# Writing the layer-norm output in bf16 for the transposes and putting off the fp32 update, in an eight-core decoder trunk

### What does this kernel compute?

```python
def trunk_layer(x, ...):                     # DEPTH = 4 layers, D_MODEL = 1024
    h = x @ w_in                             # u | v | q | k | v | gates
    y_a = sgu(u, layer_norm(gelu(v)), w_s, b_s)   # chunks of 128 positions
    y_b = swa(q, k, v, bias, mask, sinks)         # window of 128, 16 heads, 4 kv heads
    mix = (g_a * (y_a @ w_pa) + g_b * (y_b @ w_pb)) @ w_o
    x = layer_norm(DEEPNORM_ALPHA * x + mix, ln1_g, ln1_b)
    ffn = (jax.nn.silu(x @ w_gate) * (x @ w_up)) @ w_down     # D_FF = 2816
    x = layer_norm(DEEPNORM_ALPHA * x + ffn, ln2_g, ln2_b)
    return x, new_k, new_v, va
```

### Which lines change?

The second pass of ln_group writes its result as bf16 into one of two buffers (scr2k and the first half of tmpv) in place of x_tok; the transposes and the copy to xT follow at once, tile by tile, and the cast on ACT is left out. The update of x_tok in fp32 is computed by a second run of the same pass, kept in a list; one is taken off the list after every third ws_job (the gate, up, q, k, u products), and load_ln runs all that are left before it loads other scales. make_xT stays in use for the input of each group. In the last layer LN2 is as before.

```diff
--- before.py
+++ after.py
@@ -171,6 +171,7 @@
         lnst = sb("lnst", [128, 64], F32)
         mv2 = sb("mv2", [128, GT, 2], F32)
         xbf = scr2k[:, :].bitcast(BF16)
+        xbfs = [(xbf, "scr2k"), (tmpv[:, 0:512].bitcast(BF16), "tmpv")]
 
         uT = R1[:, 0:8 * T].rearrange("p (c t) -> p c t", c=8)
         va = R1[:, 8 * T:16 * T].rearrange("p (t f) -> p t f", t=GT)
@@ -420,7 +421,7 @@
             op(DVE, lambda h: h.bn_stats(out=lnst[:, 6:12], in_=src[:, 512:1024]), (xk(tl),) + kk, kk)
             op(DVE, lambda h: h.bn_aggr(out=mv2[:, tl, :], in_=lnst[:, 0:12]), kk, kk)
 
-        def ln_group(tls, eps):
+        def ln_group(tls, eps, want_xT=True):
             kk = ("lnst",)
             var = mv2[:, :, 1]
             vv, ti, tf, yy, tt = lnst[:, 16:23], lnst[:, 24:31], lnst[:, 32:39], lnst[:, 40:47], lnst[:, 48:55]
@@ -437,10 +438,38 @@
                 src = x_tok[:, tl, :]
                 op(DVE, lambda h, src=src, tl=tl: h.scalar_tensor_tensor(out=src, in0=src, scalar=mv2[:, tl, 0:1], in1=lnbuf[:, 0, :],
                                                                           op0=ALU.subtract, op1=ALU.mult), (xk(tl), "lnbuf") + kk, (xk(tl),))
-                op(DVE, lambda h, src=src, tl=tl: h.scalar_tensor_tensor(out=src, in0=src, scalar=lnst[:, 40 + tl:41 + tl], in1=lnbuf[:, 1, :],
-                                                                          op0=ALU.mult, op1=ALU.add), (xk(tl), "lnbuf") + kk, (xk(tl),))
+                if want_xT:
+                    i = xbi[0] % 2
+                    xbi[0] += 1
+                    xb, xkey = xbfs[i]
+                    op(DVE, lambda h, src=src, tl=tl, xb=xb: h.scalar_tensor_tensor(out=xb, in0=src, scalar=lnst[:, 40 + tl:41 + tl], in1=lnbuf[:, 1, :],
+                                                                                 op0=ALU.mult, op1=ALU.add), (xk(tl), "lnbuf") + kk, (xkey,))
+                    bank, bkey = nb()
+                    pe([lambda t, c=c, xb=xb: t.transpose(out=bank[:, c * 128:(c + 1) * 128], in_=xb[:, c * 128:(c + 1) * 128], identity=ident[:])
+                        for c in range(8)], (xkey, "c:ident"), (bkey,))
+                    copy(evac_eng(), xT[:, :, tl * 128:(tl + 1) * 128], bank[:, :].rearrange("p (c t) -> p c t", c=8), (bkey,), [K("xT", tl)])
+
+                def passB(src=src, tl=tl):
+                    op(DVE, lambda h: h.scalar_tensor_tensor(out=src, in0=src, scalar=lnst[:, 40 + tl:41 + tl], in1=lnbuf[:, 1, :],
+                                                              op0=ALU.mult, op1=ALU.add), (xk(tl), "lnbuf") + kk, (xk(tl),))
+                if want_xT:
+                    deferred.append(passB)
+                else:
+                    passB()
+
+        deferred = []
+        xbi = [0]
+
+        def run_deferred(n=1):
+            for _ in range(n):
+                if deferred:
+                    deferred.pop(0)()
+
+        def flush_deferred():
+            run_deferred(len(deferred))
 
         def load_ln(l, which):
+            flush_deferred()
             dma(spq, lnbuf[:, 0, :], lnp[l, 2 * which:2 * which + 1, :].partition_broadcast(128), writes=("lnbuf",))
             dma(spq, lnbuf[:, 1, :], lnp[l, 2 * which + 1:2 * which + 2, :].partition_broadcast(128), writes=("lnbuf",))
 
@@ -462,7 +491,12 @@
             bank, bkey = nf()
             pe([lambda t, kc=kc: t.matmul(bank[:, 0:ncol], lhsT=lhs_fn(kc), rhs=rhs(kc), start=(kc == 0), stop=(kc == 7))
                 for kc in range(8)], [slot_key] + list(rkeys), (bkey,))
+            wsj[0] += 1
+            if wsj[0] % 3 == 0:
+                run_deferred(1)
             return bank, bkey
+
+        wsj = [0]
 
         c_res = 1.0 / ALPHA
         eps_res = LN_EPS / (ALPHA * ALPHA)
@@ -927,9 +961,7 @@
                     ln_stats(tl)
                 for b_ in pl["wo"]:
                     ws.done(b_)
-                ln_group(active, eps_res)
-                for tl in active:
-                    make_xT(tl)
+                ln_group(active, eps_res, want_xT=True)
 
                 for bi, (gblk, ublk) in enumerate(pl["gu"]):
                     sg, su = ws.slot(gblk), ws.slot(ublk)
@@ -961,10 +993,10 @@
                                                                                          in1=x_tok[:, tl, hf * 512:(hf + 1) * 512], op0=ALU.mult, op1=ALU.add),
                            (bkey, xk(tl)), (xk(tl),))
                     ln_stats(tl)
-                ln_group(active, eps_res)
+                ln_group(active, eps_res, want_xT=(l < depth_run - 1))
                 for tl in active:
                     if l < depth_run - 1:
-                        make_xT(tl)
+                        pass
                     else:
                         t_ = gt(tl)
                         if t_ == SAMPLE_T:
```

### What did one profiled run look like?

How to read it: one execution, slowest core, us unless ns; L and a number is a source line. 1 busy time by engine, 2 the same in 40 slices (tenths; PEclk the granted TensorE clock), 3 DMA queues, 4 the chain that set the end, 5 groups by cost and what they waited for, 6 DMA issues and landing times.

```text
span 7685.2 us, 99350 instructions; the slowest of 8 cores (7670.3 to 7685.2 us)
## 1 busy us (share of the span) xinstructions
PE 5718.4 (74%) x33027; PEld 3137.2 (41%) x33416; DVE 3649.0 (47%) x7146; ACT 2561.3 (33%) x5017; POOL 637.1 (8%) x732
## 2 busy tenths in 40 slices
PE   4787787776677868877796887668866877596668
PEld 3354343343434444443443443334433443343344
DVE  3634635453374355347525633743474246425643
ACT  3512514232352154125314511531252135113510
POOL 0010010111001000100000010001001100110000
PEclk9798787888878988887897888779878987798779
DMA  4883493959426333722642373237214622542353
GB/s 92 126 119 41 57 120 50 126 77 133 76 38 93 52 45 41 108 34 34 88 55 45 39 102 72 45 48 107 44 31 65 95 34 42 86 63 35 54 83 53
DMA packets 778152, 527.55 MB, mean 69 GB/s; under 512 B 17809, under 2 KB 726546, under 8 KB 777266
## 3 DMA queue, kind: packets, MB, share of 16 engines
q0 software_dynamic: 749952, 429.96, 43.7%
q1 hardware_dynamic: 27698, 91.19, 4.2%
HBM read 937.90 MB, written 28.84 MB: 126 GB/s over the span
## 4 chain that ended last, share of the span: by engine, by line
PE 51%; DVE 21%; ACT 10%; issue 10%; DMA 5%; DVEq 1%; ACTq 0%; SPq 0%; POOL 0%; POOLq 0%
PE pf L463 31%; PE pf L957 9%; ACT R L607 4%; DVE R L590 3%; DVE stA L593 3%; PE pf L920 3%; DMA ring<-w_up 2%; DVE x_tok L438 2%; DVE x_tok L440 2%; ACT L607 2%; PE pf L549 2%; DVE tmpv L410 1%; PE pb L450 1%; PE pf L735 1%; ACT scr2k L302 1%
## 5 line engine op out<-in xcount | busy, mean ns | idle before, releaser
L463 PE MATMUL pf<-xT,ring 128*128 128x512 bf16 (+3 forms) x13460 | 2691.5, 357 | 141.3 <-DVE R L305 42.7
L463 PEld LDWEIGHTS pf<-xT,ring 128*128 128x128 bf16 x13744 | 1338.3, 101 | 1423.6 <-issue 369.2
L947 DVE TENSOR_TENSOR R<-pf,gtmp 128x512 bf16<-128x512 f32 (+1 forms) x484 | 293.5, 607 | 1218.4 <-PE pf L463 1176.2
L957 PE MATMUL pf<-R 128*128 128x512 bf16 x3183 | 699.1, 379 | 6.7 <-DVE R L947 3.0
L450 PE MATMUL pb<-ident,scr2k 128*128 128x128 bf16 x1216 | 153.8, 306 | 723.1 <-ACT scr2k L302 494.5
L943 ACT ACTIVATE gtmp<-pf 128x512 bf16<-128x512 f32 (+1 forms) x484 | 256.1, 529 | 1187.7 <-PE pf L463 1187.6
L302 ACT CAST scr2k<-x_tok 128x1024 bf16<-128x1024 f32 x152 | 159.0, 1046 | 1474.5 <-DVE x_tok L440 1058.5
L463 PE MATMUL pf<-R,ring 128*128 128x512 bf16 (+3 forms) x2784 | 578.9, 351 | 71.9 <-ACT gtmp L695 53.1
L607 ACT ACTIVATE R<-R,stA 128x256 bf16<-128x256 f32 x1120 | 568.6, 508 | 176.6 <-DVE stA L597 94.4
L264 POOL DMA_DIRECT2D ring<-w_in x264 | 231.0, 876 | 4674.3 <-PE pf L463 3486.0
L735 PE MATMUL pf<-ring,xT 128*128 128x256 bf16 x2368 | 365.6, 326 | 296.6 <-DVE R L305 171.6
(11 more groups left out here) (136 smaller groups left out, 5925.1 us busy)
## 6 DMA issues: line engine op xcount, KB each, us to landing
ring<-w_in POOLq DMA_DIRECT2D x264, 512.0 KB, 7.4
ring<-w_gate POOLq DMA_DIRECT2D x132, 512.0 KB, 8.1
ring<-w_up POOLq DMA_DIRECT2D x132, 512.0 KB, 10.0
R<-w_down POOLq DMA_DIRECT2D x24, 2816.0 KB, 23.9
lnbuf<-lnp SPq DMA_DIRECT2D x72, 512.0 KB
ring<-w_pa POOLq DMA_DIRECT2D x48, 512.0 KB, 8.2
ring<-w_pb POOLq DMA_DIRECT2D x48, 512.0 KB, 8.2
ring<-w_o POOLq DMA_DIRECT2D x48, 512.0 KB, 8.3
```

Of the source, the lines that this page charges most:

```text
L463: pe([lambda t, kc=kc: t.matmul(bank[:, 0:ncol], lhsT=lhs_fn(kc), rhs=rhs(kc), start=(kc == 0), stop=(kc == 7)) for kc in range(8)], [slot ...
L947: op(DVE, lambda h, bank2=bank2, gb_=gb_, seg=seg, n=n, c=c: h.tensor_tensor(out=hT[:, c, cols(seg)], in0=bank2[:, 0:n], in1=gtmp[:, gb_, ...
L957: pe([lambda t, kc=kc, tl=tl, hf=hf: t.matmul(bank[:, :], lhsT=hT[:, kc, tl * 128:(tl + 1) * 128], rhs=wdn[:, kc, hf * 512:(hf + 1) * 512] ...
```

### What were the times without the change?

| | before |
|---|---|
| times, us | 7703.42 and 7901.2 (median 7802.31) |
| profiled execution, time / span, us | 7686.26 / 7685.2 |
| mean granted clock of PE | 0.836 |
| busy: PE / DVE / ACT / POOL | 74% / 47% / 33% / 8% |
| chain that ended last: PE / DVE / ACT / issue / DMA | 51% / 21% / 10% / 10% / 5% |
| of it L438, L440 (the two passes of ln_group), L450 (transposes) | 2%, 2%, 1% |

### What was expected?

The prediction took the handovers between sublayers, where the matrix engine waits for vector passes and copies, as the bound: 75 us saved less 5 us for put-off updates, about 70 us from 7700; it stated 7640 us, range 7590 to 7775.

### Faster or slower?

Run time went down by 0.91%.

| | before | after |
|---|---|---|
| median of all times, us | 7704.77 (13 runs) | 7625.34 (14 runs) |
| ratio after / before, 95% interval | | 0.9909 (0.988 to 0.9937) |
| profiled execution, span of the slowest core, us | 7685.2 | 7620.4 |
| median span of the cores, die 0 / die 1, us | 7678.7 / 7674.5 | 7612.0 / 7609.1 |
| mean granted clock of PE | 0.836 | 0.839 |

The kernel is 0.9% faster.

What follows compares the result with a forecast made beforehand.

Steps and rivals of the forecast that it cites:

- What bounds the handover: From a layer norm's first pass to the next stage's first matmul: seven tiles of passes, three waits, last transposes, 25.7 us.
- the three waits: In a seven-tile handover, the vector engine waits for transposes and copies on three tiles, 2.05 us each.
- The sum of savings: Over 14 seven-tile handovers and seven shorter ones: 4 us per seven tiles on average, 75 us together.
- the seven short ones: First group's shorter handovers, 33 tiles together: saving taken in proportion to tiles, 33/7 x 4 us.
- The put-off updates: 131 fp32 updates, 168 us of vector work, run under the gate and q products; 5 us taken for them.
- The strongest counter-case: Put-off updates land in the attention stretch, all 168 us on the path: 7793 us; slower by over 2% given 0.05.

### Why was the prediction right?

**Main cause.** The kernel got 0.9% faster because 21 handovers (the stretch from the first pass of a layer norm to the end of its last transposes, in which PE mostly waits) became shorter by 65.8 us together (544.3 to 478.5 us), and the median spans of the two dies fell by 66.7 and 65.4 us. Before, DVE's copies of transposed tiles stood in its queue behind all fourteen passes of 1.28 us. The first of them kept a PSUM bank full, and with it the next transposes and the one staging buffer waited: PE stood 11.26 us, and after LN1 13.04 us of transposing lay behind the last pass. With only these copies moved to ACT, and nothing else changed, the handover of seven tiles fell from 31.15 and 27.84 us to 24.2 us. The change puts transposes and copy behind each tile's passes, and the fp32 update after the whole handover.

**What bounds the handover.** Predicted: DVE's passes, plus its wait and copy on three of seven tiles, plus the last transposes, 25.7 us after either layer norm. Measured: 25.2 to 25.5 us after LN1 and 25.3 us after LN2, from 31.15 and 27.84. A tile that ACT copies takes DVE 2.59 us, one that DVE copies 4.55 us, which is 1.96 us more where 2.05 was predicted. With all copies given to ACT in the changed kernel the three waits went and the handover was 19.8 to 20.6 us, the time 2.1% below the kernel before (ratio 0.9786, 0.9758 to 0.9814): the term is real, and the change left it in.

**The sum of savings.** Predicted 75 us: 56 for fourteen handovers of seven tiles, 19 for the seven short ones (three to six tiles) of the first group. Measured 61.8 and 4.0, so 65.8. The short ones were the mis-sized term. The saving was taken as proportional to the tiles, but before, the tail behind the passes shrinks with fewer tiles, while after, the waits come on every other tile from the first: with six tiles the handover fell from 25.3 to 22.7 us, with four it rose from 14.5 to 15.6, one with five rose from 17.1 to 18.2, and three tiles stayed at 11.0. For the long ones 4 us on average was close to 5.9 or 5.7 (eight) and 2.5 (six), 4.4 on average.

**The put-off updates.** Predicted 5 us for 131 of them, against 168 us if they all fell on the path. Between the handovers of the second and third group, 98 updates (125 us of work) added about 4 us, no more than the cores differ. They ran under the gate, up, q, k and v products; in two of the six layers that follow an LN2 the last one came among the attention's instructions, and those stretches kept their length. The strongest counter-case, all of them in the attention stretch on the path, did not happen. That it matters where they run was shown with the put-off taken away: with each update run right behind its tile's copy the handovers of seven tiles were 33 us, all 21 together 620.8 us, and the median span 7751 us against 7685 for the kernel before. The put-off is what makes this fused form pay.

**What the fusion itself is worth.** The bf16 output is no faster pass (1284 ns both ways). The kernel before with nothing changed but the copies moved to ACT gained as much as the change (ratio 0.99, 0.9871 to 0.9929), with the cast and both in-place passes kept. With nothing but a second staging buffer its median span came 53 us below before: the 11 us wait stays, but the tail behind the passes shrinks from 13.0 to 10.2 us. So a gain of this size needs no less arithmetic; the order of the queue is enough, and the buffer alone brings most of it. Both shorten the same tail, so the two savings cannot be added. The fusion is worth more once ACT takes the copies: ACT's cycle of cast, wait and copy, 3.21 us a tile, then sets the pace of the kernel before, and in the fused one DVE's passes do, 2.65 us a tile; the handovers are 81.6 us shorter in all (457.9 to 376.3), the median span 85 us (7611.8 to 7526.9, one chip). A rival stands untested: of the 3.21 us ACT is idle 1.25, so the kernel before with two buffers, copies on ACT and each cast placed ahead of the previous tile's copy might come as low without the fusion.

**Start and range.** The forecast began at 7700 us and its sum, 70 us less, gives 7630; the 7640 that it states is 10 us more, without a reason given. After measured 7625.34 us as the median of all times. The ratio 0.9909 is what 70 us of 7700 gives, but that it fits to the last digit is luck: its interval, 0.988 to 0.9937, is 49 to 92 us, the median spans fell by 66, and in the sum the short handovers were taken 15 us too high and the long ones 6 us too low. Shorter handovers do not come back whole: with the copies on ACT in the changed kernel 102 us less of handovers gave some 18 us back to waits for weight blocks in the first group. In the kernel before the same move took 86 us off the handovers and 73 off the span; where those 13 us went stays open.

### What carries over to other kernels?

Before taking work off an engine, read what stands ahead of its short instructions in its queue: a 0.69 us copy behind 18 us of passes it does not need can hold banks and buffers for the whole chain. Put such a copy behind the one pass that feeds it, or give it to the engine that is idle there; this alone was worth as much as the whole change here (ratios 0.99 and 0.9909). Work that nobody waits for (here the fp32 update) is nearly free under a product and costs its full length between the transposes of a handover (142 us for 110 passes here), so it must be moved behind them. And where few tiles share a weight block, look for the wait that is next: shorter handovers there ended partly in waits for the blocks.

### What did the runs show of the hardware?

- A pass of 128x1024 with two tensor inputs takes 1284 ns with fp32 and with bf16 output. The page VectorE: DVE Perf Modes of the Trainium skill, section "The perf-mode tier table", lists `tensor_tensor`, another instruction with two tensor inputs, at its base rate of 1x for fp32 in SBUF. The equal times here would fit a limit set by the fp32 inputs; no run with bf16 inputs shows it.
- During the handover PE's granted clock is 0.50 (its level of 1.2 GHz), and in the gate stage behind it 0.99 (2.4 GHz); before, on core 2, 0.50 and 0.98. The view of windows, core 1, after (us, busy of PE, PEld, DVE, ACT, POOL, PEclk, DMA share, GB/s):

```profile
3082.00:3106.00 24.00, 6.46 (x53) 5.06 (x54) 18.93 (x17) 3.04 (x3) 0.00 (x0) 0.50 1.16 169
3106.00:3307.00 201.00, 201.00 (x1014) 99.48 (x1013) 55.11 (x83) 25.22 (x45) 19.23 (x22) 0.99 0.50 66
```

Shortening the handover did not lower the clock of the stage behind it: from LN1's handover to LN2's first pass, in the second and third group, the mean of the eight cores is 0.98 before, after, and in the changed kernel with the copies on ACT. The mean over the whole span rose from 0.836 to 0.839 and 0.843, as the stretches at 0.50 became shorter.
